# Gated delta-rule layer: heads staggered by half a head, projection in fp32r passes from a ring of weights, residual kept in DRAM

**Profiler page.** How to read it: one execution, slowest core, us unless ns; L and a number is a source line. 1 busy time by engine, 2 the same in 40 slices (tenths; PEclk the granted TensorE clock), 3 DMA queues, 4 the chain that set the end, 5 groups by cost and what they waited for, 6 DMA issues and landing times. The chain is left out here.

```text
span 4529.9 us, 55561 instructions
## 1 busy us (share of the span) xinstructions
PE 3895.2 (86%) x20933; PEld 2572.4 (57%) x20933; DVE 1634.2 (36%) x3649; ACT 1041.3 (23%) x2204; POOL 358.8 (8%) x386
## 2 busy tenths in 40 slices
PE   7999887999867777887886889889888968899988
PEld 4555463444655566666664566556656656455546
DVE  2333322110055544433332353553455353233333
ACT  2111122221144423222221222222222222111111
POOL 0000000000000011212100112112121210000000
PEclk9999898999788888898887999999989988999989
DMA  4222125122100032524221110111011102322212
GB/s 151 87 97 69 44 70 211 65 101 77 39 2 0 0 113 93 185 93 172 87 75 63 38 40 32 45 58 39 19 57 39 34 6 85 122 98 69 96 39 77
DMA packets 102999, 327.16 MB, mean 72 GB/s; under 512 B 10058, under 2 KB 48762, under 8 KB 96858
## 3 DMA queue, kind: packets, MB, share of 16 engines
q1 hardware_dynamic: 93346, 300.13, 18.5%
q0 software_dynamic: 9536, 25.49, 1.8%
HBM read 288.47 MB, written 54.24 MB: 76 GB/s over the span
## 5 line engine op out<-in xcount | busy, mean ns | idle before, releaser
L2065 PE MATMUL g_P<-hT,g_w 128*128 128x512 f32 x1024 | 489.1, 635 | 41.5 <-DMA g_w<-in_l_w_in 41.5
L392 PE MATMUL r_P<-r_w,hT 128*128 128x512 f32 x1024 | 480.7, 626 | 11.8 <-DMA r_w<-in_l_w_in 11.8
L2065 PEld LDWEIGHTS g_P<-hT,g_w 128*128 128x128 f32 x1024 | 204.4, 205 | 286.2 <-issue 249.8
L392 PEld LDWEIGHTS r_P<-r_w,hT 128*128 128x128 f32 x1024 | 199.7, 200 | 258.7 <-issue 246.1
L742 PE MATMUL np_Z<-a_w,hT 128*128 128x512 f32 x640 | 290.2, 611 | 24.4 <-DMA a_w<-in_l_w_in 21.7
L230 PE MATMUL o_acc<-o_w_low,o_og_high 128*128 128x512 f32 x512 | 210.8, 412 | 40.4 <-DVE o_w_low L207 40.4
L1427 PE MATMUL s_SA<-s_XT,a_w 128*128 128x252 f32 x1024 | 219.5, 377 | 6.6 <-ACT s_XT L1523 6.6
L404 PE MATMUL r_P<-hT,r_w 128*128 128x512 f32 x512 | 224.0, 595 | 0.0
L742 PEld LDWEIGHTS np_Z<-a_w,hT 128*128 128x128 f32 x640 | 124.2, 198 | 173.0 <-issue 173.0
L1427 PEld LDWEIGHTS s_SA<-s_XT,a_w 128*128 128x128 f32 x1024 | 193.9, 190 | 31.0 <-ACT s_XT L1523 8.3
L230 PE MATMUL o_acc<-o_w_high,o_og_low 128*128 128x512 f32 x512 | 203.0, 397 | 0.0
(11 more groups left out here) (481 smaller groups left out, 6289.5 us busy)
## 6 DMA issues: line engine op xcount, KB each, us to landing
r_w<-in_l_w_in SPq DMA_DIRECT2D x14, 3072.0 KB, 10.0
o_w<-in_l_w_out SPq DMA_DIRECT2D x64, 512.0 KB, 3.7
g_w<-in_l_w_in SPq DMA_DIRECT2D x15, 2048.0 KB, 7.7
a_w<-in_l_w_in SPq DMA_DIRECT2D x14, 2048.0 KB
r_state<-in_state_l_ret SPq DMA_DIRECT2D x16, 1024.0 KB, 5.3
out<-r_state SPq DMA_DIRECT2D x16, 1024.0 KB, 4.5
s_B<-in_cache_l_cmp SPq DMA_DIRECT2D x32, 512.0 KB, 5.8
s_A<-in_cache_l_cmp SPq DMA_DIRECT2D x32, 512.0 KB
```

What stands on the lines that cost most here:

```text
L392: last = nc.tensor.matmul(z_bank[:], m.hT[:, k, i * P:(i + 1) * P], w[:, s, k, 0:512], start=(k == 0), stop=(k == KM - 1))
L2065: last = nc.tensor.matmul(PB[i % 2][:], w[:, FS[i], k], m.hT[:, k, 0:SEQ], start=(k == 0), stop=(k == KM - 1))
```

**Old kernel.**

| | before |
|---|---|
| median of 3 runs | 4545.86 us (4535.37 to 4549.37) |
| the profiled execution | 4531.46 us, span 4529.9 us |
| mean granted TensorE clock | 0.908 |
| PE (TensorE matmul) busy | 3895.2 us, 86% |
| DVE (VectorE) busy | 1634.2 us, 36% |
| ACT (ScalarE) busy | 1041.3 us, 23% |
| POOL (GpSimd) busy | 358.8 us, 8% |
| HBM read / written | 288.47 MB / 54.24 MB |

**Reference program.**

```python
def rms_norm(x, g):
    xf = x.astype(jnp.float32)
    y = xf * lax.rsqrt(jnp.mean(xf * xf, axis=-1, keepdims=True) + EPS)
    return (y * g.astype(jnp.float32)).astype(x.dtype)
...
def gated_delta_chunked(q, k, v, log_alpha, beta, S0):
...
    def step(S, inp):
        qi, ki, vi, li, bi = inp
        g = jnp.cumsum(li, axis=-1)
        dec = jnp.exp(jnp.where(tri, g[..., :, None] - g[..., None, :], -jnp.inf))
        kk = jnp.einsum('bhid,bhjd->bhij', ki, ki)
        L = jnp.where(strict, bi[..., :, None] * kk * dec, 0.0)
        rhs = jnp.concatenate([vi * bi[..., None], ki * (bi * jnp.exp(g))[..., None]], axis=-1)
        sol = lax.linalg.triangular_solve(L, rhs, left_side=True, lower=True, unit_diagonal=True)
        u = sol[..., :dv] - jnp.einsum('bhik,bhkv->bhiv', sol[..., dv:], S)
        att = jnp.einsum('bhid,bhjd->bhij', qi, ki) * dec
        o = (jnp.einsum('bhid,bhdv->bhiv', qi * jnp.exp(g)[..., None], S)
             + jnp.einsum('bhij,bhjv->bhiv', att, u))
        gl = g[..., -1:]
        S = (S * jnp.exp(gl)[..., None]
             + jnp.einsum('bhjd,bhjv->bhdv', ki * jnp.exp(gl - g)[..., None], u))
        return S, o
...
def gdn_mixer(h, w_in, conv_w, A_log, dt_bias, onorm, w_out, conv0, S0):
    B, T, _ = h.shape
    z = h @ w_in
    c3 = 3 * D_INNER
    qkv = z[..., :c3]
    gate = z[..., c3:c3 + D_INNER]
...
    ext = jnp.concatenate([conv0, qkv], axis=1)
    conv = sum(ext[:, j:j + T] * conv_w[j] for j in range(CONV_W))
    qkv = jax.nn.silu(conv)
    q = l2_normalize(qkv[..., :D_INNER].reshape(B, T, G_HEADS, G_DK)) * (G_DK ** -0.5)
    k = l2_normalize(qkv[..., D_INNER:2 * D_INNER].reshape(B, T, G_HEADS, G_DK))
    v = qkv[..., 2 * D_INNER:].reshape(B, T, G_HEADS, G_DV)
...
    o, S = gated_delta_chunked(q.transpose(0, 2, 1, 3), k.transpose(0, 2, 1, 3), v.transpose(0, 2, 1, 3),
                               log_alpha.transpose(0, 2, 1), beta.transpose(0, 2, 1), S0)
    o = rms_norm(o.transpose(0, 2, 1, 3), onorm).reshape(B, T, D_INNER).astype(h.dtype)
    y = (o * jax.nn.silu(gate)) @ w_out
    return y, new_conv, S.astype(h.dtype)
...
    for i in range(DEPTH):
...
        hp, hs = rms_norm(xp, norm), rms_norm(xs, norm)
...
        xp, xs = xp + yp, xs + ys
```

**Change tried.** In the delta-rule layer the norm stage writes the hidden state as two fp32r tiles, `h_high` and `h_low`, instead of `hT`. The projection of a head is 4 units x 2 halves of 260 tokens (prompt and samples together) x 8 contraction blocks x 3 fp32r matmuls; it is issued in 32 pieces of 6 matmuls, laid between the steps of the delta rule. Weights come in units of 512 KB through a ring of two; ScalarE rounds each to `w_high` and GpSimd subtracts for `w_low`. The heads are staggered: one part holds the second half of the delta rule of head h - 1 (from the first level on), the first half of head h (up to the first blocks), and the projection of head h + 1. There are 18 parts where there were 9 slots. The separate sample matmuls and their transposes are gone. The residual is stored to DRAM in every norm stage, is out of SBUF during the mixers, and is read back in the output projection behind its first four pieces of weights. Loads of states and conv rows move from GpSimd's DMA queue to SyncE's.

```diff
+            sp.dma_start(m.x_dram, m.xres[:]).then_inc(x_kept, 16)
+            sp.wait_ge(x_kept, 16)
...
+                if split and t == NT:
+                    nc.scalar.copy(m.h_samples[:], tp[:, t % 2, :, 0:n])
+                if split:
+                    nc.scalar.copy(m.h_high[:, :, t * P:t * P + n], tp[:, t % 2, :, 0:n]).then_inc(high_ready, 1)
+                else:
+                    nc.scalar.copy(m.hT[:, :, t * P:t * P + n], tp[:, t % 2, :, 0:n]).then_inc(tp_used, 1)
...
+                nc.vector.tensor_tensor(m.h_low[at], tp[:, t % 2, :, 0:n], m.h_high[at].bitcast(F32),
+                                        ALU.subtract).then_inc(tp_used, 1)
...
+                if n == RING - 1:
+                    sp.dma_start(m.xres[:], m.x_dram).then_inc(x_in, 16)
...
+RING, UNITS = 2, 4 * GH
...
-        w = sb("w", [P, 4, KM, P])
+        w = sb("w", [P, RING, KM, P])
+        w_high, w_low = (ctx.enter_context(nc.sbuf_tensor(f"g_{n}", [P, RING, KM, P], F32R)) for n in ("w_high", "w_low"))
...
-        FS = (3, 0, 1, 2)
-        def slots(eng, slot):
-            slot(None, 0)
-            with eng.Fori(0, NPAIR - 1) as p:
-                slot(p, p + 1)
-            slot(NPAIR - 1, None)
+        FS = (3, 0, 2, 1)
+        CONV = (0, 2, 1)
+        parts = (slice(0, TOK // 2), slice(TOK // 2, TOK))
+        def slots(part):
+            part(None, None, (0, 0))
+            part((0, 0), None, (0, 1))
+            part((0, 1), (0, 0), (1, 0))
+        def later(eng, part):
+            with eng.Fori(1, NPAIR - 1) as p:
+                part((p, 0), (p - 1, 1), (p, 1))
+                part((p, 1), (p, 0), (p + 1, 0))
+            last = NPAIR - 1
+            part((last, 0), (last - 1, 1), (last, 1))
+            part((last, 1), (last, 0), None)
+            part(None, (last, 1), None)
+        def unit(q, e, i):
+            return 8 * q + 4 * e + i
...
+            def load_unit(q, e, i):
+                u, s = unit(q, e, i), i % RING
+                sp.wait_ge(low_ready, u + 1)
+                sp.dma_start(w[:, s], row4(m.w_in[2][bass.ds(u + RING, 1)])).then_inc(w_in[s], 16)
...
+            def low(u, s):
+                pool.wait_ge(high_ready, u + 1)
+                nc.gpsimd.tensor_tensor(w_low[:, s], w[:, s], w_high[:, s].bitcast(F32), ALU.subtract
+                                        ).then_inc(low_ready, 1)
...
-                elif i > 1:
-                    pe.wait_ge(z_copied, 4 * h + i - 1)
-                for k in range(KM):
-                    last = nc.tensor.matmul(PB[i % 2][:], w[:, FS[i], k], m.hT[:, k, 0:SEQ], start=(k == 0),
-                                            stop=(k == KM - 1))
...
+            def project(q, e, first, last):
+                for n in range(first, last):
+                    i, half, part_ = n // 8, n // 4 % 2, n % 4
+                    u, slot = unit(q, e, i), i % RING
+                    if n % 8 == 0:
+                        pe.wait_ge(low_ready, u + 1)
+                    if part_ == 0 and not (isinstance(u, int) and u == 0):
+                        pe.wait_ge(z_copied, 2 * u - 1 + half)
+                    for k in range(2 * part_, 2 * part_ + 2):
+                        for wt, h in ((w_low, m.h_high), (w_high, m.h_low), (w_high, m.h_high)):
+                            end = nc.tensor.matmul(PB[half][:, 0:TOK // 2], wt[:, slot, k], h[:, k, parts[half]],
+                                                   start=(k == 0 and wt is w_low),
+                                                   stop=(k == KM - 1 and wt is w_high and h is m.h_high))
+                    if part_ == 3:
+                        end.then_inc(z_ready, 1)
             def conv_rows(p, e):
...
-                both(conv_rows)
-                project(q, 0, 0)
-                mix(tokens, 0)
-                project(q, 0, 1)
-                mix(tokens, 1)
-                both(tokens_v)
-                project(q, 0, 2)
-                mix(turned_back, 0)
-                project(q, 0, 3)
-                mix(turned_back, 1)
-                both(decays)
-                project_samples(q, 0)
-                both(scores)
-                both(first_blocks)
-                for li in range(NL):
-                    both(level_a, li)
-                    if li == 0:
-                        turn_samples(q, 0)
-                    if li == 1:
-                        project(q, 1, 0)
-                    both(level_b, li)
-                    if li == 3:
-                        project(q, 1, 1)
-                both(solve_keys)
-                for c in range(NT):
-                    both(chunk_a, c)
-                    if c == 0:
-                        both(samples_a)
-                    both(chunk_b, c)
-                both(samples_b)
-                project(q, 1, 2)
-                both(samples_c)
-                project(q, 1, 3)
-                project_samples(q, 1)
-                turn_samples(q, 1)
-                both(outputs)
+            def part(front, back, ahead):
...
+                old(level_a, 0)
+                fill(0, 2)
+                new(conv_rows)
+                old(level_b, 0)
+                fill(2, 4)
+                old(level_a, 1)
+                fill(4, 6)
+                old(level_b, 1)
+                fill(6, 8)
+                old(level_a, 2)
+                new(tokens)
+                old(level_b, 2)
+                new(tokens_v)
+                fill(8, 9)
+                old(level_a, 3)
+                fill(9, 11)
+                old(level_b, 3)
+                fill(11, 13)
+                old(level_a, 4)
+                fill(13, 15)
+                old(level_b, 4)
+                new(turned_back)
+                old(level_a, 5)
+                fill(15, 16)
+                new(decays)
+                old(level_b, 5)
+                new(scores)
+                fill(16, 17)
+                old(solve_keys)
+                fill(17, 19)
+                old(chunk_a, 0)
+                old(samples_a)
+                old(chunk_b, 0)
+                fill(19, 20)
+                new(first_blocks)
+                for c in range(1, NT):
+                    old(chunk_a, c)
+                    fill(18 + 2 * c, 19 + 2 * c)
+                    old(chunk_b, c)
+                    fill(19 + 2 * c, 20 + 2 * c)
+                old(samples_b)
+                fill(26, 29)
+                old(samples_c)
+                fill(29, 32)
+                old(outputs)
...
+            def high(u, s, r):
+                act.wait_ge(w_in[s], 16 * (r + 1))
+                if not isinstance(u, int):
+                    act.wait_ge(z_ready, 2 * u - 2)
+                elif u >= RING:
+                    act.wait_ge(z_ready, 2 * (u - RING) + 2)
+                nc.scalar.copy(w_high[:, s], w[:, s]).then_inc(high_ready, 1)
...
+                z = PB[half][:, 0:TOK // 2]
                 if FS[i] == 3:
+                    nc.scalar.activation(m.ogT[:, bass.ds(h, 1), tokens].rearrange("p a n -> p (a n)"), z,
                                          ACT.Silu).then_inc(z_copied, 1)
                 else:
+                    nc.scalar.copy(zT[:, e, FS[i], 3 + tokens.start:3 + tokens.stop], z).then_inc(z_copied, 1)
+                if half == 1:
+                    n = 4 * e + i + RING
+                    high(8 * q + n, i % RING, (8 // RING) * q + n // RING)
...
+                dve.drain()
+                new(parameters)
+                new(conv, 1)
+                old(level, 0)
+                new(conv_samples)
+                old(level, 1)
+                old(level, 2)
+                new(sums)
+                old(level, 3)
+                new(scale)
+                old(level, 4)
+                new(scale_rest)
+                old(level, 5)
+                coming(taps)
+                coming(conv, 0)
+                new(decays)
+                new(scores)
+                old(chunk, 0)
+                old(samples_a)
+                new(first_blocks)
+                for c in range(1, NT):
+                    old(chunk, c)
+                coming(conv, 2)
+                old(samples_b)
+                new(decay_state)
+                old(out_sums)
+                old(out_scale)
+                old(outputs)
...
+                with nc.sbuf_tensor(f"xres{layer}", [P, TT, DM], F32) as m.xres:
+                    if layer == 0:
+                        load_tokens(nc, m)
+                    else:
+                        output_projection(nc, m, layer - 1)
+                    norm_and_transpose(nc, m, layer, split)
+                mixers[layer]()
```

More of the change, by code:

```diff
@@ L136, in _ @@
                                                ALU.mult, ALU.mult).then_inc(normed_ready, 1)
+                if split and t >= 1:
+                    low(t - 1)
+            if split:
+                low(TT - 1)
         @block.tensor
@@ L1782, in _ @@
         def _(pe):
+            pe.wait_ge(wab_low_ready, 1)
```

(235 more changed lines are left out.)

142 lines of the change are left out of this document (38 added, 104 removed).

**Effect.** The kernel now needs 2.6% more time.

The change makes the kernel slower: 4663.4 us median (4650.81 to 4664.92, 4 runs) against 4541.9 us (4535.37 to 4549.37, 4 runs), a ratio of 1.026 with a 95% interval of 1.0235 to 1.0287. The profiled execution has a span of 4649.1 us, 119.2 us more than before.

What follows compares the result with a forecast made beforehand. The prediction took TensorE to set the time in the delta-rule stage. It summed 4546 - 128 (projection) - 78 (weight waits) + 90 (new waits) + 20 (residual) = 4450 us, and predicted 4455 us, range 4375 to 4555 us.

Steps and rivals of the forecast that it cites:

- New waits of 5 us in each part, 90 us in all: Delta-rule stage: staggered, one head's chain must fit beside TensorE work; 5 us of new waiting in each of 18 parts.
- convolutions and scalings queued ahead of updates on VectorE: Delta-rule parts: the other head's convolutions and scalings precede some of a head's updates on VectorE; counted within the 90 us.
- its slower case: Back head's chain and queued fill and front steps add up: parts take 80 us, not 70; 4600 us; slower chance 0.16.
- The projection becomes 8.0 us a head cheaper: Delta-rule projection on TensorE: 30.5 us a head becomes 22.5 with fp32r matmuls of 260 columns; 128 us over 16 heads.
- 77.9 us of waiting for weights removed: Delta-rule projection: the single weight buffer idles TensorE 77.9 us in 17 waits; a ring of two should hide most.
- 20 us for the residual in DRAM: Residual copies: 2.62 MB takes 12 us at 211 GB/s; of eight copies most is hidden, leaving 20 us.

**Why the prediction was wrong.**

The forecast was 4455 us, faster; the kernel took 4663 us, slower by 2.6%.

**The main cause.** In the staggered order, steps that TensorE needs for one head stand in VectorE's and GpSimd's queues behind steps that wait for the other head. On VectorE the rest of the new head's scaling stands behind level 4 of the old head, and its decays behind level 5; on GpSimd the mask of level 2 stands behind the low half of the next weights. TensorE waits 4.2, 6.0 and 5.2 us for them in every full part. Moving just these three steps ahead, with no other change, took the kernel from 4663 to 4458 us, 1.8% faster than before the change. Of the 13.7 us a part that came back, 9.8 were idle time and 3.8 the same matmuls at a higher granted clock (0.87 to 0.94).

**Step by step.**

- *New waits of 5 us in each part, 90 us in all.* This is the step that failed. Per head TensorE's idle time rose from 8.7 to 19.4 us, though 1.9 us of waiting for weights went, so the new waits are 12.6 us a part, not 5; over 15 parts that is 189 us (an estimate). The forecast named convolutions and scalings queued ahead of updates on VectorE as a danger, but it priced them by a guess, and even its slower case, a part of 80 us, fell short of the 87.0 us measured. VectorE's order stands in the diff, GpSimd's in the kernel after. Going through both step by step, asking at each one what it waits for and who needs the one behind it, shows the three places, though not their prices. The forecast had nothing on GpSimd's queue, and moving its one step alone was worth 46 us.
- *The lower clock after a wait.* The forecast had no term for it. It cost 3.8 us a part, 57 us over 15 parts: more than a quarter of what the three waits cost. The Trainium skill, in "TensorE: Matmul & The Clock Gate", section "HAM oscillation — how this bites in real kernels", tells of a kernel whose TensorE drops to the lower clock at each wait between bursts and starts every burst there. The trace agrees: behind waits of 2.95, 4.15, 5.15 and 6.02 us the granted clock was 0.50, and a matmul of 260 columns started every 0.22 us there and every 0.12 us some microseconds later, at a clock of 1.00.
- *The projection becomes 8.0 us a head cheaper.* Not in the kernel as it was changed, where TensorE's busy time per head fell by 2.7 us (70.4 to 67.7), since much of it ran at the lower clock; but nearly right at an equal clock. With the three steps moved, and so at about the clock of before (0.94 to 0.93), TensorE's busy time per head is 63.9 us against 70.4, which is 6.5 us less. The pieces can account for what is missing: within one, matmuls start every 0.12 us as estimated, but the first takes 0.20 us until the next, and there are 20 restarts in a part, 1.6 us (an estimate; longer pieces were not tried). Replacing the fp32r passes by one float32 matmul made the kernel 54 us slower, so they are a gain where they stand.
- *77.9 us of waiting for weights removed.* The term was read wrongly. The view by tile adds up all engines, and waits for the same weights were counted for the matmuls and for the weight loads. The kernel before, its page's row for the matmuls and its waits of PEld in this stage:

```profile
L2065 PE MATMUL g_P<-hT,g_w 128*128 128x512 f32 x1024 | 489.1, 635 | 41.5 <-DMA g_w<-in_l_w_in 41.5
...
PEld g_P L2065 <- DMA g_w<-in_l_w_in: 36.4, 8, 7.4
```

In the whole stage the matmuls waited 41.5 us, and only 7.5 us of it in two whole pairs, 1.9 us a head. Those waits did go.

- *20 us for the residual in DRAM.* Too high. From the last transpose of the last norm to the end, which has one read of it, the kernel took 2.8 us more; up to the second layer's first projection matmul 0.3 us more. Over the traces of all five kernels with the copies the first figure lies between 1.2 us less and 2.8 us more, the second between 0.3 and 3.6 us more. A write took 10.2 us where 12 were counted.
- *Left out:* the first weights now pass ScalarE and GpSimd before TensorE may start (a wait of 9.2 us, once, where there was one of 6.0 us for the weights), and the stage's first projection matmul came 10.6 us later. In the traces of the other four kernels, which run the same instructions up to there, it came 17 to 30 us later, so one trace doesn't fix this term.

The sum fails by the first two steps. With what was measured in place of its terms it comes near the result: 4542 + 189 (waits) - 43 (projection, 2.7 us a head) - 42 (weights) + 3 (residual) + 11 (start) = 4660 us (an estimate).

With the three steps moved the kernel took 4458 us, close to the 4455 forecast, but not by the forecast's terms: the projection gave 104 us rather than 128 (6.5 us a head), the weights 41.5 rather than 77.9, the new waits that are left cost 2.7 us a part rather than 5 (idle time 0.9 us above before, with 1.9 us of waiting for weights gone), and the residual a few microseconds rather than 20. That the two numbers lie so near each other is luck.

**What to carry to other kernels.**

When two pieces of work are interleaved on engines that work in order, write out the queue of each engine and ask at every step what it waits for and who needs the step behind it; an engine that is busy for only 25% of the time can still set the pace, as three misplaced steps cost 206 us here. A step whose inputs come early goes ahead of one whose input comes late, and a step that feeds TensorE goes ahead of one that feeds the next head. Price a wait of TensorE with what follows at the lower clock, and read idle time from a view of one engine, since a view over several counts one wait more than once.

**What the runs showed that was not expected.**

- At each turn of the loop TensorE stood for 2.9 to 3.4 us with no releaser in the profile, once in two parts, and behind the one looked at it started again at the lower clock. Before, that place had 0.5 us, put down to ScalarE. The loop's body holds more instructions than before, and the instruction queue moved 132 packets against 72; whether the fetch is the reason wasn't tried. These waits come to 15.6 us in five turns; with the three steps moved they are still there, 15.0 us.
- Four writes and four reads of the 2.62 MB residual, 10.2 us for a write, cost little: 0.3 us up to the second layer's first projection matmul and 2.8 us over the last layer. In the trace no addition to the residual waits for its read.
- fp32r matmuls of 260 columns keep their pace with a new 128x128 weight load for each: a start every 0.12 us at a granted clock of 1.00, where 512 columns took 0.23 us.
